# Half-tile norms on the unscaled residual and a projection moved into the expert loop of a two-block kernel

### What is the reference?

```python
# end of the first block (32 experts of width 1024, top 4)
h = h + moe(rms_norm(h, ffn_norm), w_router, b_router, w_gate, b_gate, w_up, b_up, w_down, b_down)
gate = sigmoid(rms_norm(h, ple_gate_norm) @ w_ple_gate)     # 256x1024 by 1024x1024
e = rms_norm(p @ w_ple_proj, ple_post_norm)                 # 256x256 by 256x1024
h = h + gate * e
# start of the second block
z = rms_norm_2(h, norm1_w_2) @ w_in_2                       # q, k, v, hgrn q and f, i, g, two gates
q, k = partial_rope(rms_norm_2(q, ...)), partial_rope(rms_norm_2(k, ...))
```

### Which lines change?

It transposes h by half tiles without scaling, as soon as each half is summed; the norm's weights (now in another channel order, with the matrices loaded to match) are multiplied in at the transposes' eviction. The scale of each token goes into the evictions of the products; the two parts that stand transposed (hgrn q and f) are multiplied on VectorE by a row of scales, which two matmuls with a diagonal matrix make. The projection of p and its norm run on TensorE, ScalarE and VectorE after 12 of the 32 experts, from a copy of its weights that is loaded outside the ring. The first block's down bias is added after 6 experts instead of within the first, on banks zeroed while the router works. The list of middle loads has one entry less, so that the matrices fall into other ring buffers.

```diff
-        middle = [(cols("w_ple_proj", 0, 1024), 4), (cols("w_ple_gate", 0, 512), 6), ...
+        middle = [(chunks("w_ple_gate", 0, 512), 3), (chunks("w_ple_gate", 512, 512), 4),
...
+            pool.dma_start(w_p, w["w_ple_proj"][0].rearrange("(p c) n -> p c n", p=P)).then_inc(sem("p_loaded"), 16)
...
 # ScalarE
+                    with act.Fori(0, EMB_AT) as p:
+                        chained(p)
+                    act.wait_ge(sem("p_turned"), 1)
+                    act.copy(pT, bank(5).rearrange("p (c t) -> p c t", c=2)).then_inc(sem("p_copied"), 1)
+                    for a in range(TT):
+                        act.wait_ge(sem("emb_copied"), a + 1)
+                        act.activation(squares_out[:, a, :], emb[:, a, :], ACT.Square, accum_out=qss[:, a:a + 1])...
...
+            def leave_gate(b):
+                act.activation(xs[...], bank(b), ACT.Sigmoid, scale=rstd[:, a:a + 1]).then_inc(sem("ple_gate"), 1)
...
             for i in range(4):
                 leave(i)
...
+            act.wait_ge(sem("hq_scaled"), 4)
+            act.activation(fg, fg, ACT.Sigmoid).then_inc(sem("f_sig"), 1)
...
 # VectorE
+            def moe_sum(b):
+                tt(half(h, b), bank(b), half(h, b), ALU.add).then_inc(sem("moe_out"), 1)
+            def leave_turned_2(k, b):
+                tt(xT[:, 4 * n:4 * n + 4, a * P:(a + 1) * P], bank(4 + b)..., gchunk[:, k, ...], ALU.mult)...
+            moe_sum(0)
+            moe_sum(1)
+            leave_turned_2(G_NORM, 0)
+            leave_turned_2(G_NORM, 1)
+            moe_sum(2)
+            moe_sum(3)
+            token_scale(G_NORM)
+            leave_turned_2(G_NORM, 2)
+            leave_turned_2(G_NORM, 3)
...
+            for b in range(3):
+                embed(b)
+            leave_turned_2(N1_NORM, 0)
+            leave_turned_2(N1_NORM, 1)
+            embed(3)
+            leave_turned_2(N1_NORM, 2)
+            leave_turned_2(N1_NORM, 3)
+            token_scale(N1_NORM)
...
+            def scale_tokens(i):
+                dve.wait_ge(sem("dense2"), 5 + i)
+                tt(v, bank(i % 2)..., scale_row[:, None, :].broadcast_to([P, 2, T]), ALU.mult).then_inc(sem("hq_scaled"), 1)
+            for i in range(4, 6):
+                scale_tokens(i)
             dve.wait_ge(sem("root"), QK2_NTH)
...
+            for i in range(6, 8):
+                scale_tokens(i)
             rope(qk2, 1, 10)
...
 # TensorE
-                        else:
-                            for a in range(TT):
-                                for j in range(2):
-                                    pe.matmul(bank(2 * a + j), gates_T..., bias_dn..., start=True, ...)
...
+                    with pe.Fori(0, BIAS_AT - 1) as n:
+                        chained(n + 1, n)
+                    for a in range(TT):
+                        for j in range(2):
+                            pe.matmul(bank(2 * a + j), gates_T..., bias_dn..., start=False, ...)
+                    with pe.Fori(BIAS_AT - 1, EMB_AT - 1) as n:
+                        chained(n + 1, n)
+                    pe.wait_ge(sem("p_loaded"), 32)
+                    ...   4 transposes of p, 8 matmuls into banks 4 and 5, by tile
+                    pe.wait_ge(sem("emb_copied"), 2)
+                    with pe.Fori(EMB_AT - 1, E - 1) as n:
+                        chained(n + 1, n)
...
-            norm(G_NORM)
...
-            norm(N1_NORM)
...
+            turn_half(G_NORM, 0, "moe_out")
+            turn_half(G_NORM, 1, "moe_out")
+            ple_gate(0)
+            turn_half(G_NORM, 2, "moe_out")
+            turn_half(G_NORM, 3, "moe_out")
+            ple_gate(1)
+            ple_gate(2)
+            turn_half(N1_NORM, 0, "embedded")
+            turn_half(N1_NORM, 1, "embedded")
+            ple_gate(3)
+            project(0, turn_last_halves)
+            project(1)
+            ...   2 matmuls of ones by the diagonal of scales
+            for i in range(2, 8):
                 project(i)
             pe.wait_ge(sem("roped"), 3)
```

More of the change, by code:

```diff
@@ L49 @@
 A_NORM, F_NORM, G_NORM, N1_NORM, N2_NORM = range(5)
-NORM_NTH = (1, 5, 6, 8, 11)
-QK_NTH, SUB_NTH, EMB_NTH, QK2_NTH, HG_NTH = (2, 3), 4, 7, 9, 10
+NORM_NTH = (1, 5, 7, 8, 11)
+QK_NTH, SUB_NTH, EMB_NTH, QK2_NTH, HG_NTH = (2, 3), 4, 6, 9, 10
+BIAS_AT, EMB_AT = 6, 12
 Q, K, U, V = range(4)
@@ L173, in two_blocks, with chunks @@
         W2 = "w_in_2"
[L174 to L179, removed]
+        def chunks(name, lo, n):
+            return w[name][0].rearrange("(c p) n -> p c n", p=P)[:, :, lo:lo + n], DC, n
+        middle = [(chunks("w_ple_gate", 0, 512), 3), (chunks("w_ple_gate", 512, 512), 4),
+                  (chunks(W2, 0, 512), 6), (chunks(W2, 512, 256), 8), (chunks(W2, 768, 512), 10),
+                  (chunks(W2, 1280, 512), 12), (chunks(W2, 1792, 512), 14), (chunks(W2, 2304, 512), 16),
+                  (chunks(W2, 2816, 512), 18), (chunks(W2, 3328, 512), 20), (chunks(W2, 3840, 512), 22),
+                  (chunks(W2, 4352, 512), 24), (cols("w_branch_attn_2", 0, 1024), 28),
+                  (cols("w_branch_hgrn_2", 0, 1024), 32), (cols("w_out_2", 0, 512), 34), (cols("w_out_2", 512, 512), 36)]
         in_slot = [len(range(s, len(middle), SLOTS)) for s in range(SLOTS)]
@@ L259, in two_blocks @@
         pT = scr[:, 512:1024].rearrange("p (c t) -> p c t", t=T)
-        emb = scr[:, 2048:4096].rearrange("p (a n) -> p a n", a=TT)
-        junk2 = scr[:, 4096:6144].rearrange("p (a n) -> p a n", a=TT)
+        w_p = scr[:, 2304:4352].rearrange("p (c n) -> p c n", c=2)
+        emb = scr[:, 4352:6400].rearrange("p (a n) -> p a n", a=TT)
+        diag = scr[:, 8448:8704].rearrange("p (a t) -> p a t", a=TT)
+        scale_row = scr[:, 8704:8960]
         qT2 = scr[:, 0:1024].rearrange("p (i t) -> p i t", t=T)
@@ L306, in late @@
                     .then_inc(sem("late_loaded"), 16)
-            for k, name in enumerate(("ffn_norm", "ple_gate_norm", "norm1_w_2", "norm2_w_2")):
-                late(gcol[:, k + 1, :], w[name][0].rearrange("(p c) -> p c", p=P))
-            for k, name in enumerate(("ffn_norm", "norm2_w_2")):
+            for k, name in ((F_NORM, "ffn_norm"), (N2_NORM, "norm2_w_2")):
+                late(gcol[:, k, :], w[name][0].rearrange("(p c) -> p c", p=P))
+            for k, name in enumerate(("ffn_norm", "norm2_w_2", "ple_gate_norm", "norm1_w_2")):
                 late(gchunk[:, k, :], w[name][0].rearrange("(c p) -> p c", p=P))
@@ L580, in experts, with chained @@
                 if k == 0:
-                    with act.Fori(0, E) as p:
+                    def chained(p):
                         sigmoid(q, p, p, 0)
@@ L586, in experts @@
                         leave_y(q, p, p, 0)
+                    with act.Fori(0, EMB_AT) as p:
[4 more added lines that the diff above has]
+                        act.wait_ge(sem("emb_copied"), a + 1)
+                        act.activation(squares_out[:, a, :], emb[:, a, :], ACT.Square,
+                                       accum_out=qss[:, a:a + 1]).then_inc(sem("emb_sumsq"), 1)
+                    act.wait_ge(sem("mean_sq"), EMB_NTH)
+                    act.activation(qrt[:, 0:2], qms[:, 0:2], ACT.Sqrt).then_inc(sem("root"), 1)
+                    with act.Fori(EMB_AT, E) as p:
+                        chained(p)
                 else:
@@ L623, in _ @@
-            act.wait_ge(sem("mean_sq"), EMB_NTH)
-            act.activation(rt, ms, ACT.Sqrt).then_inc(sem("root"), 1)
+            norm(G_NORM, lambda a: act.wait_ge(sem("moe_out"), 2 * a + 2))
+            act.wait_ge(sem("rstd"), 2)
+            def leave_gate(b):
+                a, n = b // 2, b % 2
+                act.wait_ge(sem("dense2"), b + 1)
+                act.activation(xs[:, a, 512 * n:512 * (n + 1)], bank(b), ACT.Sigmoid, scale=rstd[:, a:a + 1]).then_inc(sem("ple_gate"), 1)
             for b in range(4):
-                n, a = b // 2, b % 2
-                act.wait_ge(sem("dense2"), 5 + b)
-                act.activation(xs[:, a, 512 * n:512 * (n + 1)], bank(4 + b), ACT.Sigmoid).then_inc(sem("ple_gate"), 1)
@@ L631, in _ @@
-            norm(N1_NORM, lambda a: act.wait_ge(sem("embedded"), a + 1))
+                leave_gate(b)
+            norm(N1_NORM, lambda a: act.wait_ge(sem("embedded"), 2 * a + 2))
+            act.wait_ge(sem("rstd"), 3)
             def leave(i):
-                act.wait_ge(sem("dense2"), 9 + i)
+                act.wait_ge(sem("dense2"), 5 + i)
                 b, a = bank(i % 2), i % 2
+                by_row = rstd[:, a:a + 1]
                 if i < 2:
-                    ins = act.copy(Z[:, a, 0:512].rearrange("p (i j d) -> p j i d", i=4, j=2),
-                                   b.rearrange("p (j i d) -> p j i d", j=2, i=4))
+                    ins = act.activation(Z[:, a, 0:512].rearrange("p (i j d) -> p j i d", i=4, j=2),
+                                         b.rearrange("p (j i d) -> p j i d", j=2, i=4), ACT.Identity, scale=by_row)
@@ L640, in leave @@
                 elif i < 4:
```

(165 more changed lines are left out.)

58 lines of the change are left out of this document (21 added, 37 removed).

### What does the profiler show before the change?

The page is one execution under the profiler, slowest core; times in us unless marked ns, Lnnn a source line. Parts: engine busy times, 40 slices in busy tenths (PEclk is TensorE's granted clock), DMA queues, the critical chain, the costliest instruction groups (busy, mean ns, idle before and its releaser), DMA issues.

```text
span 1868.3 us, 28199 instructions
## 1 busy us (share of the span) xinstructions
PE 1713.5 (92%) x12024; PEld 775.8 (42%) x12024; DVE 388.0 (21%) x922; ACT 264.2 (14%) x541; POOL 27.5 (1%) x106
## 2 busy tenths in 40 slices
PE   7989999999999999999999878999989888888887
PEld 3533333333332333323333234756446555555554
DVE  2532112111111111111112122333331111111111
ACT  2311111111111111111111111130111111111111
POOL 3010000000000000000000000000000000000000
PEclk9989999999999999999999989999989999999999
DMA  9539999999999999999999965522348999999996
GB/s 308 197 111 409 428 429 428 428 429 428 428 429 428 428 429 428 428 430 428 429 430 427 429 239 189 177 96 88 108 166 344 428 428 428 429 428 429 429 428 295
DMA packets 71774, 667.70 MB, mean 357 GB/s; under 512 B 11472, under 2 KB 13280, under 8 KB 33728
## 3 DMA queue, kind: packets, MB, share of 16 engines
q1 hardware_dynamic: 69136, 665.55, 85.7%
q0 software_dynamic: 384, 0.93, 0.2%
q10 hardware_dynamic: 2224, 0.79, 0.2%
HBM read 666.20 MB, written 1.05 MB: 357 GB/s over the span
## 4 chain that ended last, share of the span: by engine, by line
DMA 52%; PE 44%; DVE 2%; SPq 1%; ACT 1%; issue 1%; DVEq 0%
DMA ring<-in_w_up 34%; DMA ring<-in_w_up_experts 17%; PE ps L1438 14%; PE ps L1611 12%; PE ps L1465 4%; PE ps L1269 3%; PE ps L1423 2%; PE ps L1492 2%; PE ps L1337 1%; PE ps L1511 1%; DMA ring<-in_w_in 1%; SPq L333 1%; PE ps L1711 1%; PE ps L1448 0%; PE ps L1432 0%
## 5 line engine op out<-in xcount | busy, mean ns | idle before, releaser
L1438 PE MATMUL ps<-ring,Z 128*64 128x512 f32 x3168 | 708.9, 598 | 35.0 <-DMA ring<-in_w_up 34.3
L1438 PEld LDWEIGHTS ps<-ring,Z 128*64 128x64 f32 x3168 | 218.6, 137 | 498.8 <-issue 416.7
L1465 PE MATMUL ps<-ring,Z 128*32 128x128 f32 x4096 | 247.0, 408 | 62.6 <-DMA ring<-in_w_gate_experts 33.1
L1465 PEld LDWEIGHTS ps<-ring,Z 128*32 128x32 f32 x4096 | 148.2, 126 | 152.3 <-DMA ring<-in_w_up_experts 44.2
L1611 PE MATMUL ps<-ring,xT 128*128 128x512 f32 (+1 forms) x384 | 161.1, 576 | 1.5 <-DVE xT L718 0.9
L965 DVE TENSOR_SCALAR Z<-ps 128x512 f32<-128x512 f32 x33 | 22.8, 691 | 432.5 <-PE ps L1438 432.5
L1423 PE MATMUL ps<-h,Z 128*32 128x256 f32 (+1 forms) x800 | 106.0, 477 | 4.3 <-DVE Z L936 4.3
L1611 PEld LDWEIGHTS ps<-ring,xT 128*128 128x128 f32 x384 | 71.8, 190 | 80.5 <-issue 77.8
L967 DVE TENSOR_SCALAR Z<-ps 128x512 f32<-128x512 f32 x33 | 22.8, 692 | 248.9 <-PE ps L1438 248.9
L563 ACT COPY Z<-ps 128x256 f32<-128x256 f32 x65 | 24.2, 372 | 342.0 <-PE ps L1473 342.0
L572 ACT COPY Z<-ps 128x512 f32<-128x512 f32 (+1 forms) x65 | 31.3, 481 | 289.7 <-PE ps L1438 246.2
(11 more groups left out here) (355 smaller groups left out, 1070.7 us busy)
## 6 DMA issues: line engine op xcount, KB each, us to landing
ring<-in_w_gate SPq DMA_DIRECT2D x66, 2048.0 KB, 23.0
ring<-in_w_up SPq DMA_DIRECT2D x66, 2048.0 KB, 25.6
ring<-in_w_down SPq DMA_DIRECT2D x66, 2048.0 KB, 21.4
ring<-in_w_gate_experts SPq DMA_DIRECT2D x32, 2048.0 KB, 17.0
ring<-in_w_up_experts SPq DMA_DIRECT2D x32, 2048.0 KB, 21.5
ring<-in_w_down_experts SPq DMA_DIRECT2D x32, 2048.0 KB, 13.0
ring<-in_w_in SPq DMA_DIRECT2D x13, 2048.0 KB, 11.6
ring<-in_w_out SPq DMA_DIRECT2D x4, 2048.0 KB, 16.7
```

What stands on the lines that cost most here:

```text
L1438: last = pe.matmul(dst[CAP * j:CAP * (j + 1)], lhsT, rhs(j), start=start, stop=True, skip_group_check=True)
L1465: last = pe.matmul(bank(4)[CAP2 * t:CAP2 * (t + 1), P * s:P * (s + 1)], picked[:, chunk * CAP2:(chunk + 1) * CAP2], v[:, c, t:512:4], star ...
```

### How long did it take before?

| what | value |
| --- | --- |
| median of three runs | 1870.73 us |
| profiled execution, its own time and span | 1870.01 us, span 1868.3 us |
| TensorE, VectorE, ScalarE busy | 92%, 21%, 14% |
| 200 to 1050 us (first expert loop) | TensorE busy 815.45 of 850 us, 429 GB/s, granted clock 1.00 |
| 1100 to 1159 us (the two middle norms, the gate) | TensorE busy 44.36 of 59 us, 282 GB/s, granted clock 0.88 |
| 1159 to 1280 us (projections of the second block) | TensorE busy 120.49 of 121 us, 125 GB/s, granted clock 1.00 |
| rotary step of the second block, VectorE (L739 to L741) | 1187.91 to 1190.02 us |
| first expert loads of the second block issued | 1318.31, 1334.72, 1350.76, 1368.11, 1382.72, 1383.09 us |
| first expert product of the second block starts | 1398.01 us |

### Did it help?

The kernel now needs 1.3% less time.

The changed kernel takes 1845.56 us (median of 1844.79 to 1850.13) against 1871.43 us for the kernel before, measured beside it: a ratio of 0.9866 with a 95% interval of 0.9852 to 0.988, 25.9 us less. Measured once more beside a later experiment, it takes 1850.12 us against 1870.89 us: 0.9882 (0.9866 to 0.9899), 20.8 us less.

A forecast was written before the change was run, and what follows sets the result against it. It took TensorE as the path in the rewritten stretch, 58.3 us between the first block's last scatter and the second block's first projection. Sum: 1870.7 - 15.0 - 1.2 = 1854.5 us, range 1849.5 to 1861.

The forecast's parts named there:

- 15.0 us net between the loops: Between the expert loops: first projection about 19.8 us earlier, less 1.8 us for transposes and scale row and 3.0 us rotary idle.
- the gate wait for its weights: Between the loops: half tiles ready near 1103.6 us, gate weights last, their doubled first load landing at an estimated 1105.9 us.
- the first projection near 1139 us: Second block: gate product 27.5 us, slow clock some 3, four half-tile transposes 2.4, so projection starts about 19.8 us earlier.
- the 3 us: Gate product between the loops: some 3 us of slow clock, as in the first matmuls at 1112.63 us before.
- two late transposes and the row of scales: Between the loops, set against the earlier projection: they add 1.8 us.
- 3.0 us for the rotary step: After the last f projection and its scaling: VectorE's rotary step, 2.1 us and hidden before, leaves TensorE idle about 3.0 us.
- the projection of p costs nothing in the expert loop: Expert loop: some 11 us on TensorE, which waits 34.3 us for weights, fit into the load queue and cost nothing.
- the moved bias: First expert loop: moving the bias closes about 1 us of a gap in the loads; 1.2 us in the sum.
- the second block's first expert loads come later without harm: Second block: its first loads come one stage later, still ahead of their use; no cost in the sum.
- the sum's silent assumption: Start of the first expert loop: no clock term stated; the sum subtracts only 1.2 us beside the 15.0 us.

### Why was the prediction right in direction and too small?

The main cause of the gain is the stretch between the two expert loops. From the end of the first block's last scatter to the first projection of the second block it shrank from 58.3 to 36.25 us, and 4.3 us of the 22.1 were given back behind it: 17.8 us net in the first pair of traces. A second trace of the changed kernel shows 89.8 us from that scatter to the projection behind the rotary step, where the first shows 90.0 and the kernel before 107.8. So this part agrees to 0.2 us between two traces whose whole spans differ by 5.3 us.

Two runs show what it is made of. With the projection of p moved almost to the end of the expert loop, so that few waits are left to absorb it, the kernel took 1858.0 us; run by run that is about 10.6 us more than the changed kernel. With TensorE held until the token scales were known, it took 1858.4 us, and the trace shows 7.2 us of waits and 5.3 us of lower clock behind them. Of these 12.5 us, 1.7 fall behind the first projection. So the two parts, the moved projection and the scaling that no product waits for, account for the gain between the loops: 10.6 and 10.8 us beside the 22.1 that were taken out there. What the half tiles alone bring was not tried apart.

The steps of the prediction, which summed 1.2 us in the first expert loop and 15.0 us net between the loops, one by one:

- It had the gate wait for its weights and start 5.3 us after the last scatter, from the landing time of a smaller load. It started 5.26 us after it, and the trace names the load as what ended the wait. Right.
- It put the first projection near 1139 us, 38.4 us after the scatter. It was 36.25 us: the lower clock at the gate's start cost 1.9 us and not 3 (8.80 us for 16 instructions instead of 6.9; the row of the kernel before from which the 3 us were taken, again 8.80 us for 16, gives the same 1.9), and four half-tile transposes took 1.75 us instead of 2.4. Right in its parts, 2.1 us too dear.
- It charged 1.8 us for two late transposes and the row of scales and 3.0 us for the rotary step. Measured: 1.3 us, and a pause of 2.81 us that VectorE's rotary step ends. Right, a little too dear.
- It said that the projection of p costs nothing in the expert loop, since a load lands 21.4 us after issue though it passes in 4.9. The loads fell back by 11.7 us at that point and had made it up six experts later, 1.86 us per expert. Right, with a limit: moved to one expert before the loop's end, it costs 10.6 us.
- It gave the moved bias "about 1 us", 1.2 in its sum. From the first load of the loop to its last up loads the four traces with the bias after 6 experts and the projection after 12 need 903.3 to 903.6 us; the kernel before and the changed kernel with the bias put back need 904.7 and 904.9. That is 1.2 to 1.6 us. Right.
- It had the second block's first expert loads come later without harm. From the projection behind the rotary step to the store the two traces need 653.9 and 654.2 us. Right.
- **The step that failed** is the sum's silent assumption that the loop's start runs at the clock that the trace of before shows, so that the loop can gain only the 1.2 us of the moved bias. In the first trace of the changed kernel it gained 6.0 us, in the second 0.4. Ahead of the first expert TensorE pauses several times, the longest time for 1.8 us, and whether it then runs at 0.5 or near full clock changed from one execution of the same program to the next: 0.93 against 0.50 from 126 to 134 us. Counted from the router's first product, the first load of the loop was issued after 18.0 us in the first trace, after 21.6 in the second and after 21.6 in the kernel before. At the loop's last loads the two traces of the changed kernel were 3.7 us apart, so the lost time was not made up. The round for the overfull expert added 2.6 us of the same kind in the second trace. Its router had started 0.7 us earlier, and so its last scatter came 5.6 us later, at 1098.20 instead of 1092.61 us.

That the zeroing matmuls raise the clock is not shown: without them the kernel took 1851.1 us beside 1850.1 us for the changed kernel, and added alone to the old kernel they gave a ratio of 1.0003. High mean clocks occur without them as well: with the zeroing out and the bias put back, two executions stood at 0.992 and 0.993. Whether they make the higher level likelier isn't settled by so few executions: of the profiled executions with the moved bias and the zeroing, two of four show it (0.93 and 0.84 in that stretch); of the three without zeroing none does (0.50 each), nor does the old kernel with zeroing (0.51).

So the first pair of traces, 25.3 us apart where 16.2 were forecast, misses by three terms: 4.8 us in the first expert loop, 3.6 of them from the clock ahead of its first load, which the range did not allow for; 2.8 us from there to the rotary step (3.0 in the second trace); and 1.7 us at the store. In the second trace the loop's gain was 0.8 us below the forecast, and the time fell into the range. Which of the two an execution does was chance as far as the runs show: four of the eight executions of the changed kernel lie within the range of 1849.5 to 1861, four below it.

The 1.7 us at the store stay open. From the issue of the store to the end both traces with the old stretch between the loops (the kernel before, and that with zeroing added) show 6.0 and 6.25 us, all six with the new one 4.3 to 4.4. The stores of the kernel before and then of the changed kernel, in the last 7 us:

```profile
out<-h SPq DMA_DIRECT2D x2, 512.0 KB, 3.7
```

```profile
out<-h SPq DMA_DIRECT2D x2, 512.0 KB, 2.7
```

The instructions are the same, and no run isolated the reason.

### What carries over to other kernels?

Work of an engine with waits in a loop bound by transfers can be put into that loop for nothing, if enough rounds follow to pay it back: here each expert gave back 1.86 us, so that 11.7 us after 12 of 32 experts cost nothing, and after 31 about 10.6 us. A scale that is constant along a product's rows belongs in its eviction: then squares, root and reciprocal run beside the product, and the pause they make falls away together with the lower clock that follows the pause. And a forecast for a kernel with such pauses needs a range that allows for the swing of its own repeats: eight executions of the changed kernel spread over 5.7 us and thirteen of the kernel before over 6.7 us, where the three at hand ahead of the forecast spread over 2.3 us.

### What did the runs show of the hardware?

The granted clock after a pause is not a property of the program: identical instructions ran at 0.93 and at 0.50 in the same stretch, and two traces of one kernel differ by 5.6 us at the end of the first loop. The Trainium skill, page "TensorE: Matmul & The Clock Gate", section "What's actually happening", says that the monitor of TensorE's activity runs freely and isn't set back when a kernel starts, so that the point of change depends on where the work happens to fall. The rows agree in kind. The Trainium skill, the same page, section "What you observe", puts the swing of that point from run to run at half a microsecond either way, for matmuls issued back to back. Here, behind several pauses, the first load of the loop, counted from the router's first product, moved by 3.6 us between two executions. For this kernel the measurement decides.

A pause can cost more than its length here. Held for 5.17 us, TensorE took 6.39 us for eight instructions that take 3.60 otherwise, and a pause of 2.81 us later in the same run, harmless in the changed kernel's trace, cost another 1.7 us. The Trainium skill, page "TensorE: Matmul & The Clock Gate", section "HAM oscillation — how this bites in real kernels", describes bursts that start at the lower clock after each wait for a transfer. The gate's first product, 8.80 us for 16 instructions behind the wait for its weights, agrees.
